# Layer norm scale and bias on VectorE, one silu per chunk and all returned chunks on ScalarE, in a two-half decoder layer

## The chip, the cores and the metric

The kernel runs on the eight cores of one Trainium2 chip. Each core computes one prompt request of 2048 tokens and sixteen sample requests of 8 tokens; no data passes between cores. The metric is the device time of the slowest core in microseconds, lower is better.

## The reference, cut to what matters

One decoder layer of four sub-layers, each between two RMS norms and added to the residual: a SwiGLU feed-forward, a token mixer, attention into 256 memory tokens, a second feed-forward. The change lies in the mixer's second half:

```python
glu = z_v * jax.nn.sigmoid(z_gate)
c, new_conv31 = causal_dwconv(glu, conv31_buf, p['conf_conv_w'], p['conf_conv_b'])
y_conf = jax.nn.silu(layernorm(c, p['conf_ln_g'], p['conf_ln_b']))
out = jnp.concatenate([y_lru, y_conf], axis=-1) @ p['w_out']

def layernorm(x, g, b):
    xf = x.astype(jnp.float32)
    xc = xf - jnp.mean(xf, axis=-1, keepdims=True)
    y = xc * lax.rsqrt(jnp.mean(xc * xc, axis=-1, keepdims=True) + EPS)
    return (y * g.astype(jnp.float32) + b.astype(jnp.float32)).astype(x.dtype)
```

The model has 1024 channels, so c has 8 chunks of 128 channels.

## The kernel before, in words

**Tiling.** Channels lie on the 128 partitions and tokens on the free axis. The tokens are cut into two halves, a and b, of three passes each (`si` 0 to 2): half a takes 384 prompt tokens in each pass, half b 256, 256 and 384, and 128 sample tokens ride in b's mixer in pass 0. So a tile is 128x384, but 128x256 in b's pass 1. Weights stream through a ring of 12 slabs of 512 KB, filled by DMAs that GpSimd issues in order as TensorE frees slots.

**Order.** Every engine runs one fixed list of instructions. Each stream of work (half a, half b, the recurrences, the long convolutions, memory, sample) is a generator; a string per engine, `TURNS`, written into the kernel, says which stream goes on next up to its following `yield`. Behind a `yield` stand waits on semaphores. An engine that waits holds up all that is later in its list, of the other half as well. Halves a and b are meant to fill each other's gaps on TensorE.

**The stage around the change.** The 31-wide convolution is done with its channels in another order: each tile is 4 groups of channels by a quarter of the tokens (`jn` = 96 columns, 64 in b's pass 1), and a partition's channel differs from group to group. When all 8 chunks of a half are convolved:
- `ln` unit: VectorE splits the sums over the chunks into two bf16 parts (L1296, L1298, the event `cq`), TensorE adds them up over the partitions (L704), ScalarE takes the mean (L988) and VectorE the variance (L1304, L1306), ScalarE makes 1/sigma by a logarithm and an exponential (L858, L860).
- `ls` units, chunk d = 0 to 7: VectorE subtracts the mean (L1312) and multiplies by 1/sigma (L1316), the event `t`. ScalarE applies scale, bias and silu in one activation per group, four in a chunk since scale and bias are a column per group (L1001), into `Gp`, which has two buffers. TensorE brings the chunk back to channel order with 16 small matmuls (L711, shown under its helper's line L553) into a PSUM bank (the event `back`). The bank is copied to `big` in bf16 (the event `conf`): by VectorE for even d (L1320), by ScalarE for odd d (L1007).
- `out` units, d = 0 to 7: 16 matmuls each (L722); the first eight of a chunk read the recurrence's part of `big`, the last eight the chunks just returned. Only out d = 0 waits for them.

In TensorE's list all eight `ls` units of half a come with nothing of b between them but b's `ln` unit (in passes 1 and 2 that is ahead of a's last two, in pass 0 behind the last). Half b's eight `ls` units come next, threaded between a's `out` units: in pass 0 the order is out 0, out 1, back 0, back 1, out 2, back 2 and 3, out 3, back 4 and 5, out 4, back 6 and 7, out 5. ScalarE's copies of the output chunks (L890, L891) stand between b's silus. In VectorE's list the end of b's recurrence (`mix_tail`, L1247 to L1285) stands between a's third and fourth chunk, and b's `cq` behind a's chunk 6 or 7.

Of the kernel before, what the change touches and what calls it, by code (L numbers as in the profile page):

```python
# [308 lines left out]
def build_program():  # L309
# [78 lines left out]
    with ExitStack() as st:  # L388
# [131 lines left out]
        def tensor_program(pe):  # L520
# [159 lines left out]
            def mixer(si, g):  # L680
# [25 lines left out]
                for d in range(8):  # L706
                    yield start(sid, si, "mx", "ls", d)
                    b = bank(("conf", si, sid, d), act_mix if d % 2 else dve_mix, "conf", si, sid, d)
                    pe.wait_ge(*act_mix("silu", si, sid, d))
                    for p in range(4):  # L710
                        ins = group(phases(b[:, :n])[:, p, :], [(back[:, p, 3 - f:131 - f], g.Gp[d % 2][:, f, :jn]) for f in range(4)])  # L711
                    ins.then_inc(*pe_mix.up("back", si, sid, d))
                for d in range(8):
# [5 lines left out]
                    for k in range(16):  # L719
                        if d == 0 and k >= 8:  # L720
                            pe.wait_ge(*(act_mix if k % 2 else dve_mix)("conf", si, sid, k - 8))
                        ins = pe.matmul(b[:, :n], sv[:, k, :], g.big[:, k, :n], start=(k == 0), stop=(k == 15))  # L722
# [125 lines left out]
        def scalar_program(act):  # L848
# [121 lines left out]
            def conv_square(si, g, c):  # L970
# [6 lines left out]
                act.activation(out=(g.sd if c else g.qsum)[:, :n], in_=g.c[c][:, :n], func=AF.Square).then_inc(*act_mix.up("csq", si, sid, c))  # L977

            def mixer(si, g):
                sid = g.sid  # L980
# [12 lines left out]
                for d in range(10):  # L993
                    if d < 8:
                        yield start(sid, si, "mx", "ls", d) - 1.0
                        tables(SILU)
                        act.wait_ge(*dve_mix("t", si, sid, d))
                        if d >= 2:
                            act.wait_ge(*pe_mix("back", si, sid, d - 2))
                        for f in range(4):  # L1000
                            ins = act.activation(out=g.Gp[d % 2][:, f, :jn], in_=groups(g.c[d][:, :n])[:, f, :], func=AF.Silu,  # L1001
                                                 bias=phased[:, 2, d, f:f + 1], scale=phased[:, 1, d, f:f + 1])
                        ins.then_inc(*act_mix.up("silu", si, sid, d))
                    if d >= 3 and d % 2:
                        yield end(sid, si, "mx", "ls", d - 2)
                        act.wait_ge(*pe_mix("back", si, sid, d - 2))
                        act.activation(out=by_phase(g.big[:, 6 + d, :n]), in_=phases(ps[bank_of["conf", si, sid, d - 2]][:, :n]), func=AF.Copy).then_inc(  # L1007
                            *act_mix.up("conf", si, sid, d - 2))
                yield from post(si, "mx", g, "out", lambda d: V("g_mix_post", d))
# [97 lines left out]
        def vector_program(dve):  # L1107
# [179 lines left out]
            def mixer(si, g):  # L1287
# [20 lines left out]
                for d in range(10):  # L1308
                    if d < 8:
# [5 lines left out]
                        dve.wait_ge(*dve_mix("t0", si, sid, d))  # L1315
                        dve.tensor_tensor(out=cg, in0=cg, in1=for_groups(g.rstd, jn), op=ALU.mult).then_inc(*dve_mix.up("t", si, sid, d))  # L1316
                    if d >= 2 and d % 2 == 0:
                        yield end(sid, si, "mx", "ls", d - 2)
                        dve.wait_ge(*pe_mix("back", si, sid, d - 2))
                        dve.tensor_copy(out=by_phase(g.big[:, 6 + d, :n]), in_=phases(ps[bank_of["conf", si, sid, d - 2]][:, :n])).then_inc(  # L1320
                            *dve_mix.up("conf", si, sid, d - 2))
                yield from post_add(si, "mx", g)
# [348 lines left out]
```

## Time and profile before

| | us |
|---|---|
| median of the two runs shown | 2147.84 (2124.35 and 2171.33) |
| profiled execution, its own time | 2117.15 |
| its span on the slowest core (core 7) | 2115.6 (other cores from 2099.6) |
| TensorE busy on matmuls | 1873.2 |
| ScalarE busy | 1053.1 |
| VectorE busy | 885.2 |
| 16 DMA engines, MB moved | 234.91 |

The profile is of one execution, on the core that took longest. Times are from the span's start. PE is TensorE's matmul, PEld its weight load, ACT ScalarE, DVE VectorE, POOL GpSimd. A buffer's number is left out of its name (`Gp_a` is either of two). The granted clock is the share of TensorE's full clock that it was given.

### The profile page before, as it was taken

To read this page: it belongs to the slowest core of one execution; us is meant where nothing else is said; L and a number is where in the kernel's file an instruction comes from. 1 tells how busy PE (TensorE), PEld (TensorE's weight loads), DVE (VectorE), ACT (ScalarE), POOL (GpSimd) and SP (SyncE) were. 2 spreads that over 40 slices of the span, in tenths; PEclk is the share of its full clock that TensorE was granted. 3 is DMA by queue.
4 is the path that set the end of the run, shared out by engine and by line. 5 is a ranking of instruction groups with operands and counts; after the bars stand their busy time and mean duration, and the time that the engine had idled before them with its cause. 6 is when DMAs were issued, how large, how long until landed. Compare 5 with 4: busy or idle time off the path is not lost.

```text
span 2115.6 us, 41692 instructions; the slowest of 8 cores (2099.6 to 2115.6 us)
## 1 busy us (share of the span) xinstructions
PE 1873.2 (89%) x14744; PEld 1211.6 (57%) x14744; DVE 885.2 (42%) x1989; ACT 1053.1 (50%) x2001; POOL 220.8 (10%) x421
## 2 busy tenths in 40 slices
PE   6999888769989989988859999999998985999996
PEld 3455465555657756756646556655655653655663
DVE  2220465874452052155774342033116668445213
ACT  2322467986633231246786641242134998765122
POOL 1111111100111120001110000000110110000100
PEclk9999999969989989989979999999998997999998
DMA  9698557734499999757864454566652665424641
GB/s 182 105 189 128 91 81 125 132 61 80 91 171 169 155 176 177 123 90 116 145 111 78 112 91 76 95 130 120 115 99 53 120 118 98 77 45 81 100 70 68
DMA packets 78072, 234.91 MB, mean 111 GB/s; under 512 B 8080, under 2 KB 25360, under 8 KB 77456
## 3 DMA queue, kind: packets, MB, share of 16 engines
q0 software_dynamic: 60048, 208.53, 59.0%
q1 hardware_dynamic: 17824, 23.71, 3.9%
q8 instruction: 126, 2.06, 0.4%
q14 instruction: 74, 0.61, 0.1%
HBM read 428.78 MB, written 13.38 MB: 209 GB/s over the span
## 4 chain that ended last, share of the span: by engine, by line
PE 67%; DVE 12%; ACT 8%; issue 5%; DMA 5%; DVEq 0%; POOL 0%; ACTq 0%; SPq 0%; POOLq 0%
PE ps L553 55%; PE ps L722 5%; ACT L855 2%; PE ps L659 2%; DMA ring<-wgu 2%; DVE x_b L1137 2%; DMA ring<-taps 2%; PE ps L575 1%; DVE yg_a L1118 1%; DVE yg_b L1135 1%; PE ps L568 1%; PE ps L647 1%; PE ps L636 1%; DVE TX_b L1265 1%; DMA ring<-wd 1%
## 5 line engine op out<-in xcount | busy, mean ns | idle before, releaser
L553 PE MATMUL ps<-yg_a,ring 128*128 128x384 bf16 x2976 | 522.7, 333 | 21.0 <-ACT TX_b L926 10.7
L553 PE MATMUL ps<-yg_b,ring 128*128 128x384 bf16 (+1 forms) x2976 | 456.9, 310 | 9.2 <-ACT TX_a L926 9.1
L553 PEld LDWEIGHTS ps<-yg_a,ring 128*128 128x128 bf16 x2976 | 295.5, 100 | 224.9 <-issue 46.3
L553 PEld LDWEIGHTS ps<-yg_b,ring 128*128 128x128 bf16 x2976 | 291.0, 98 | 154.3 <-issue 14.1
L553 PE MATMUL ps<-big_a,ring 128*128 128x384 bf16 x1248 | 214.5, 326 | 4.6 <-DMA ring<-wd 2.6
L855 ACT ACT_TABLE_LOAD x167 | 214.3, 1283 | 4.1 <-PEq L310 1.1
L553 PE MATMUL ps<-big_b,ring 128*128 128x384 bf16 (+2 forms) x1504 | 202.5, 286 | 5.5 <-DMA ring<-kTs 3.2
L1147 DVE TENSOR_TENSOR big_b<-Cp_b,ps 128x384 bf16<-128x384 f32 (+1 forms) x132 | 67.3, 510 | 311.4 <-PE ps L553 302.9
L907 ACT ACTIVATE Cp_a<-ps 128x384 f32<-128x384 f32 x132 | 64.8, 491 | 247.2 <-PE ps L553 234.1
L1147 DVE TENSOR_TENSOR big_a<-Cp_a,ps 128x384 bf16<-128x384 f32 x132 | 72.7, 554 | 245.1 <-PE ps L553 244.3
L553 PEld LDWEIGHTS ps<-big_a,ring 128*128 128x128 bf16 x1248 | 121.3, 98 | 83.9 <-issue 6.7
L553 PEld LDWEIGHTS ps<-big_b,ring 128*128 128x128 bf16 x1504 | 130.3, 98 | 67.7 <-issue 8.4
L907 ACT ACTIVATE Cp_b<-ps 128x384 f32<-128x384 f32 (+1 forms) x132 | 60.1, 455 | 216.7 <-PE ps L553 200.6
L890 ACT ACTIVATE sd_a<-ps 128x384 bf16<-128x384 f32 x96 | 47.3, 492 | 211.6 <-PE ps L553 189.2
L1135 DVE TENSOR_TENSOR yg_a<-yg_a,rstd_a 128x384 f32<-128x384 f32 x96 | 53.1, 553 | 215.2 <-ACT rstd_a L860 215.2
L1445 POOL DMA_DIRECT2D ring<-wgu x132 | 69.9, 537 | 583.3 <-PE ps L553 466.9
L890 ACT ACTIVATE sd_b<-ps 128x384 bf16<-128x384 f32 (+1 forms) x96 | 43.5, 453 | 104.6 <-PE ps L553 74.6
L553 PE MATMUL ps<-Gp_a,back_sb 128*128 128x96 bf16 x384 | 31.9, 265 | 44.7 <-ACT Gp_a L1001 44.7
L1445 POOL DMA_DIRECT2D ring<-taps x72 | 38.3, 536 | 316.7 <-PE ps L553 154.8
L722 PE MATMUL ps<-big_a,ring 128*128 128x384 bf16 x384 | 69.9, 338 | 0.6 <-ACT big_a L1007 0.6
L1445 POOL DMA_DIRECT2D ring<-wd x66 | 34.9, 529 | 303.8 <-PE ps L553 290.6
L722 PE MATMUL ps<-big_b,ring 128*128 128x384 bf16 (+1 forms) x384 | 59.3, 308 | 0.0
(265 smaller groups left out, 2420.1 us busy)
## 6 DMA issues: line engine op xcount, KB each, us to landing
ring<-wgu POOLq DMA_DIRECT2D x132, 512.0 KB, 10.7
ring<-wd POOLq DMA_DIRECT2D x66, 512.0 KB, 6.9
ring<-win POOLq DMA_DIRECT2D x48, 512.0 KB, 9.7
ring<-taps POOLq DMA_DIRECT2D x48, 512.0 KB, 8.5
ring<-wout POOLq DMA_DIRECT2D x24, 512.0 KB, 10.1
ring<-kTs POOLq DMA_DIRECT2D x16, 512.0 KB, 10.1
ring<-vs POOLq DMA_DIRECT2D x16, 512.0 KB, 12.6
ring<-taps POOLq DMA_DIRECT2D x24, 256.0 KB, 7.5
```

Of the source, the lines that this page charges most:

```text
L553: ins = pe.matmul(out, l, m, start=(k == 0), stop=(k == n - 1))
L568: pe.matmul(ps[g.stat][:, :n], ones[:, :], g.roll[:, d % 2, :n], start=(d == 0), stop=(d == 7)).then_inc(*pe_norm.up("ysum", si, tag, g.si ...
L575: ins = pe.matmul(out, w[:, k, :], g.hT[:, k, :n], start=(k == 0), stop=(k == 7))
L659: ins = pe.matmul(bv[:, f, 0:m], w, g.Y[c % 2][:, f, o:o + m], start=(o == 0), stop=(o == NTAP - 1))
L722: ins = pe.matmul(b[:, :n], sv[:, k, :], g.big[:, k, :n], start=(k == 0), stop=(k == 15))
L855: act.preload_act_table_set(fits[0])
L890: act.activation(out=g.roll[:, d % 2, :n], in_=src, func=AF.Square).then_inc(*act_norm.up("ysq", si, tag, sid, d))
L907: act.activation(out=g.Cp[j % 2][:, :n], in_=ps[bank_of["gate", si, tag, sid, j]][:, :n], func=AF.Silu).then_inc(*act_ffn.up("silu", si, t ...
L1135: dve.tensor_tensor(out=g.yg[:, d, :n], in0=g.yg[:, d, :n], in1=g.rstd[:, :n], op=ALU.mult).then_inc(*dve_norm.up("ygr", si, tag, sid, d))
L1137: dve.tensor_tensor(out=g.x[:, d, :n], in0=xb[:, d, :n], in1=g.yg[:, d, :n], op=ALU.add).then_inc(*dve_norm.up("x", si, tag, sid, d))
L1147: dve.tensor_tensor(out=g.big[:, j, :n], in0=g.Cp[j % 2][:, :n], in1=ps[bank_of["up", si, tag, sid, j]][:, :n], op=ALU.mult).then_inc(*dve ...
L1445: pool.dma_start(out=ring[n % NRING][:, :src.shape[1]], in_=src).then_inc(slab_in[n % NRING].sem, 16)
```

## The change

VectorE applies the layer norm's scale and bias to the whole chunk with two more tensor_tensor passes, each waiting for the one before (`P(name, d, jn)` spreads a column per group over the tokens by a stride of zero). ScalarE takes the silu of all four groups in one activation without scale and bias, and copies all eight returned chunks: chunk d-2 right behind silu d for even d, and chunk 6 and 7 together at the end. VectorE copies none; its `yield` stays, so the turns of all engines are as before. TensorE and the DMAs do what they did.

```diff
--- before.py
+++ after.py
@@ -705,7 +705,7 @@
                 ins.then_inc(*pe_mix.up("ln", si, sid))
                 for d in range(8):
                     yield start(sid, si, "mx", "ls", d)
-                    b = bank(("conf", si, sid, d), act_mix if d % 2 else dve_mix, "conf", si, sid, d)
+                    b = bank(("conf", si, sid, d), act_mix, "conf", si, sid, d)
                     pe.wait_ge(*act_mix("silu", si, sid, d))
                     for p in range(4):
                         ins = group(phases(b[:, :n])[:, p, :], [(back[:, p, 3 - f:131 - f], g.Gp[d % 2][:, f, :jn]) for f in range(4)])
@@ -718,7 +718,7 @@
                         pe.wait_ge(*dve_mix("ylru", si, sid, 7))
                     for k in range(16):
                         if d == 0 and k >= 8:
-                            pe.wait_ge(*(act_mix if k % 2 else dve_mix)("conf", si, sid, k - 8))
+                            pe.wait_ge(*act_mix("conf", si, sid, k - 8))
                         ins = pe.matmul(b[:, :n], sv[:, k, :], g.big[:, k, :n], start=(k == 0), stop=(k == 15))
                     ins.then_inc(*pe_norm.up("y", si, "mx", sid, d))
                     freed((sid, si, "mx", "out", d), [(si, "mx", "out", d)], pe_norm)
@@ -976,6 +976,12 @@
                     act.wait_ge(*dve_mix("qsum", si, sid, c - 1))
                 act.activation(out=(g.sd if c else g.qsum)[:, :n], in_=g.c[c][:, :n], func=AF.Square).then_inc(*act_mix.up("csq", si, sid, c))
 
+            def unsorted(si, g, d):
+                n = n_in(g.sid, si, "mx")
+                act.wait_ge(*pe_mix("back", si, g.sid, d))
+                act.activation(out=by_phase(g.big[:, 8 + d, :n]), in_=phases(ps[bank_of["conf", si, g.sid, d]][:, :n]), func=AF.Copy).then_inc(
+                    *act_mix.up("conf", si, g.sid, d))
+
             def mixer(si, g):
                 sid = g.sid
                 n = n_in(sid, si, "mx")
@@ -997,15 +1003,14 @@
                         act.wait_ge(*dve_mix("t", si, sid, d))
                         if d >= 2:
                             act.wait_ge(*pe_mix("back", si, sid, d - 2))
-                        for f in range(4):
-                            ins = act.activation(out=g.Gp[d % 2][:, f, :jn], in_=groups(g.c[d][:, :n])[:, f, :], func=AF.Silu,
-                                                 bias=phased[:, 2, d, f:f + 1], scale=phased[:, 1, d, f:f + 1])
-                        ins.then_inc(*act_mix.up("silu", si, sid, d))
+                        act.activation(out=g.Gp[d % 2][:, :, :jn], in_=groups(g.c[d][:, :n]), func=AF.Silu).then_inc(*act_mix.up("silu", si, sid, d))
+                        if d >= 2 and d % 2 == 0:
+                            unsorted(si, g, d - 2)
                     if d >= 3 and d % 2:
                         yield end(sid, si, "mx", "ls", d - 2)
-                        act.wait_ge(*pe_mix("back", si, sid, d - 2))
-                        act.activation(out=by_phase(g.big[:, 6 + d, :n]), in_=phases(ps[bank_of["conf", si, sid, d - 2]][:, :n]), func=AF.Copy).then_inc(
-                            *act_mix.up("conf", si, sid, d - 2))
+                        if d == 9:
+                            unsorted(si, g, 6)
+                        unsorted(si, g, d - 2)
                 yield from post(si, "mx", g, "out", lambda d: V("g_mix_post", d))
 
             def attention(si, g):
@@ -1313,12 +1318,14 @@
                         if d == 0:
                             dve.wait_ge(*act_norm("lnrstd", si, "ln", sid))
                         dve.wait_ge(*dve_mix("t0", si, sid, d))
-                        dve.tensor_tensor(out=cg, in0=cg, in1=for_groups(g.rstd, jn), op=ALU.mult).then_inc(*dve_mix.up("t", si, sid, d))
+                        dve.tensor_tensor(out=cg, in0=cg, in1=for_groups(g.rstd, jn), op=ALU.mult).then_inc(*dve_mix.up("t1", si, sid, d))
+                        dve.wait_ge(*dve_mix("t1", si, sid, d))
+                        dve.tensor_tensor(out=cg, in0=cg, in1=P("conf_ln_g", d, jn), op=ALU.mult).then_inc(*dve_mix.up("t2", si, sid, d))
+                        dve.wait_ge(*dve_mix("t2", si, sid, d))
+                        dve.tensor_tensor(out=cg, in0=cg, in1=P("conf_ln_b", d, jn), op=ALU.add).then_inc(*dve_mix.up("t", si, sid, d))
                     if d >= 2 and d % 2 == 0:
                         yield end(sid, si, "mx", "ls", d - 2)
-                        dve.wait_ge(*pe_mix("back", si, sid, d - 2))
-                        dve.tensor_copy(out=by_phase(g.big[:, 6 + d, :n]), in_=phases(ps[bank_of["conf", si, sid, d - 2]][:, :n])).then_inc(
-                            *dve_mix.up("conf", si, sid, d - 2))
+                        pass
                 yield from post_add(si, "mx", g)
 
             def attention(si, g):
```

## Rows read from the trace of the kernel before

**Rows 1.** Busy time by stretch: a's `ls` units, pass 0 to 2, then b's.

```profile
core 7: us, PE busy (x) PEld busy (x) DVE busy (x) ACT busy (x) POOL busy (x), PEclk, DMA share, GB/s
443.41:465.04 21.63, 11.86 (x145) 10.68 (x146) 18.15 (x38) 18.49 (x41) 0.00 (x0) 0.58 0.20 39
1086.88:1105.86 18.98, 11.35 (x144) 10.35 (x145) 16.81 (x36) 17.42 (x42) 0.00 (x0) 0.55 0.58 117
1773.70:1794.56 20.86, 10.79 (x144) 9.83 (x145) 18.19 (x36) 18.29 (x42) 0.00 (x0) 0.66 0.11 22
465.04:486.45 21.41, 19.96 (x216) 13.81 (x214) 12.39 (x22) 21.01 (x50) 0.00 (x0) 0.99 0.01 2
1105.86:1137.77 31.91, 28.92 (x267) 18.12 (x264) 8.42 (x19) 23.80 (x57) 0.00 (x0) 0.89 0.00 1
1794.56:1817.81 23.25, 23.11 (x232) 15.72 (x230) 11.57 (x19) 22.45 (x52) 0.00 (x0) 0.95 0.01 2
```

**Rows 2.** Timeline of VectorE, `ls` units of pass 0: start, us, what.

```profile
443.41 0.55 DVE L1312 TENSOR_TENSOR yg_a<-yg_a,csum_a 128x384 f32<-128x384 f32 x1
444.06 0.56 DVE L1316 TENSOR_TENSOR yg_a<-yg_a,rstd_a 128x384 f32<-128x384 f32 x1
444.54 0.55 DVE L1312 TENSOR_TENSOR yg_a<-yg_a,csum_a 128x384 f32<-128x384 f32 x1
...
446.80 0.55 DVE L1247 SCALAR_TENSOR_TENSOR TX_b<-TX_b 128x384 f32<-128x384 f32 x1
...
451.02 1.01 DVE L1320 CAST big_a<-ps 128x384 bf16<-128x384 f32 x1
451.82 0.59 DVE L1312 TENSOR_TENSOR yg_a<-yg_a,csum_a 128x384 f32<-128x384 f32 x1
...
460.12 0.56 DVE L1316 TENSOR_TENSOR TX_a<-TX_a,rstd_a 128x384 f32<-128x384 f32 x1
...
461.99 0.56 DVE L1298 TENSOR_TENSOR Cp_b<-qsum_b,Cp_b 128x384 bf16<-128x384 f32 x1
...
467.81 0.56 DVE L1316 TENSOR_TENSOR yg_b<-yg_b,rstd_b 128x384 f32<-128x384 f32 x1 [0.97 <-ACT rstd_b L860]
```

**Rows 3.** Timeline of ScalarE, the same stretch.

```profile
453.23 1.54 ACT L1001 ACTIVATE Gp_a<-yg_a,phased_sb 128x96 bf16<-128x96 f32 x4 [1.51 <-DVE yg_a L1316]
454.68 1.03 ACT L1007 ACTIVATE big_a<-ps 128x384 bf16<-128x384 f32 x1
455.43 2.94 ACT L1001 ACTIVATE Gp_a<-big_a,phased_sb 128x96 bf16<-128x96 f32 x8
...
464.05 1.03 ACT L1007 ACTIVATE big_a<-ps 128x384 bf16<-128x384 f32 x1 [0.77 <-PE ps L553]
```

**Rows 4.** Timeline of TensorE, pass 0, from a's first back to out 5.

```profile
448.23 2.87 PE L553 MATMUL ps<-Gp_a,back_sb 128*128 128x96 bf16 x32 [10.49 <-ACT Gp_a L1001]
...
464.40 0.84 PE L553 MATMUL ps<-Cp_b,alike 128*128 128x96 bf16 x8
...
465.04 5.62 PE L722 MATMUL ps<-big_a,ring 128*128 128x384 bf16 x32
...
486.45 2.76 PE L722 MATMUL ps<-big_a,ring 128*128 128x384 bf16 x16
```

**Rows 5.** Timeline of TensorE, pass 1, out 0 to out 1.

```profile
1109.03 0.32 PE L722 MATMUL ps<-big_a,ring 128*128 128x384 bf16 x1 [0.56 <-ACT big_a L1007]
1111.78 1.01 PE L553 MATMUL ps<-Gp_b,back_sb 128*128 128x64 bf16 x16 [2.42 <-ACT Gp_b L1001]
1112.60 5.17 PE L722 MATMUL ps<-big_a,ring 128*128 128x384 bf16 x16
```

**Rows 6.** Line L1001: who waited for it, us and times.

```profile
  PE ps L553: 48.2, 21
```

**Rows 7.** Timeline, the nearest rows to the new instructions: VectorE L1228, ScalarE L977.

```profile
440.44 0.55 DVE L1228 SCALAR_TENSOR_TENSOR TX_b<-ps,phased_sb 128x384 f32<-128x384 f32 x1
...
451.21 0.51 ACT L977 ACTIVATE sd_b<-TX_b 128x384 f32<-128x384 f32 x1
```

## Prediction, made before the result was known

> **What bounds the kernel now.** I began with the page's busy table, which names TensorE as the busiest engine, and then asked where TensorE itself stands idle near the change. The table of stretches [rows 1] answers it: in each pass a's eight returned chunks take 19 to 22 us (21.63, 18.98, 20.86), in which TensorE is busy 11 to 12 us, at 0.55 to 0.66 of its clock. In b's eight the picture is another: TensorE is busy 19.96 of 21.41 us, 28.92 of 31.91 and 23.11 of 23.25. So a stage of a lasts as long as VectorE and ScalarE take to hand over the chunks, and a stage of b as long as TensorE's own work. In a's stages VectorE is busy 18.15 of 21.63, 16.81 of 18.98 and 18.19 of 20.86 us, ScalarE 18.49, 17.42 and 18.29. Neither has much to spare. The list of who waited for the silus gives 48.2 us [rows 6], and read by itself it accuses ScalarE. But 10.5 us of it is one wait ahead of the first chunk of a pass [rows 4], which is the way through the variance, and further on ScalarE itself stood 1.51 us waiting for L1316 [rows 3]. VectorE's timeline shows what drives the stage: its instructions follow each other without a pause from 443.41 on, with b's recurrence among them [rows 2].
>
> **VectorE, what is added.** A step that waits for the one before starts 0.65 us after it (443.41 to 444.06), one that doesn't 0.48 us after it (444.06 to 444.54) [rows 2]. A chunk before: 0.65 + 0.48 = 1.13 us. After: three dependent steps and one free, 3 x 0.65 + 0.48 = 2.43 us, so +1.30 us a chunk. The new passes are not in the trace. The nearest row is L1228, which reads the same kind of spread column, at 0.55 us [rows 7], as long as the passes L1312 and L1316, so I take their steps. The lower bound is 0.48 us for each new step, +0.96 a chunk, if its wait costs nothing.
>
> **VectorE, what is removed.** Each copy of an even chunk took its engine 0.80 us (451.02 to 451.82) [rows 2]. Three of the four of a half stand ahead of chunk 7.
>
> **ScalarE.** Four activations took 0.36 us each in a row (8 in 2.94, the last of them lasting some 0.45), about 1.44 us a chunk [rows 3]. One of 384 columns lasts about 0.51 us, as L977 does [rows 7], and lets the next in after some 0.43: -1.0 us a chunk. Four more copies come in a half, at 0.75 us each (454.68 to 455.43) [rows 3]. Per stage 8 x 1.0 - 4 x 0.75 = 5 us less. Only what stands behind VectorE's last chunk counts for the time.
>
> The page "ScalarE: Activation LUTs" of the Trainium skill (Step-by-step, "Free affine") says that scale and bias are applied inside the activation, which speaks against taking them out. The same page (What ACT_TABLE_LOAD costs) has a fixed part per activation with a charge for each pointer operand; by it I estimate 452 ns for 96 columns with both pointers and 506 ns for 384 with none, close to the 1.54 us that four take [rows 3] and to L977's 0.51 [rows 7]. By its table of rules multiplications and additions belong on VectorE, which as a forecast would be the first rival below.
>
> **Pass 0, half a.** I walk VectorE's list from 443.41 with the new steps. Chunks 0 to 2 end at 450.70, b's recurrence piece takes 4.22 us (446.80 to 451.02) and goes to 454.92, chunks 3 and 4 to 459.78, one step of b's sums, chunks 5 and 6, another step, chunk 7: VectorE is free at 468.01 where it was at 460.60, +7.4. In short: 8 x 1.30 = 10.4, less 3 x 0.80 for the copies, less 0.6 for short pauses that fill. b's `cq` follows and ends at 469.97 instead of 462.55 [rows 2]. TensorE's next work behind a's last chunk is b's `ln` unit. Its second part began at 464.40 [rows 4], 1.85 us after its `cq` was there, since a's last chunk held it; so 1.8 of the 7.4 us are hidden, and it begins at 469.97. Out 0 follows 0.64 us behind, at 470.6 instead of 465.04: +5.6. ScalarE's last copies (silu 7 at 468.1, then chunks 5, 6, 7) are done at 471.0, and out 0 reads them only behind its first eight matmuls, so four copies more cost nothing here. The first copy of each pair lies under VectorE's next chunk.
>
> **Pass 0, half b.** VectorE had 12.39 us of work in 21.41 [rows 1]. It gains 8 x 1.30 - 4 x 0.80 = 7.2, which would fit, but the pace tells: TensorE takes two chunks of b in each 4.1 us (out 2.76 and two returns of 0.68), VectorE now gives two in 4.86. The multiplication by b's 1/sigma, at 467.81 [rows 2], comes at 473.4. With three more steps for the first chunk (1.8) and 7 x 2.43 the last one is ready at 492.3, has its silu at 492.7 and is returned at 493.4, where out 5 starts, 6.9 us behind 486.45 [rows 4]. So this half adds 1.3, and pass 0 costs 6.9.
>
> **Pass 1.** VectorE's chunk 7 is late by 8 x 1.30 less 2.4 for the copies and, with fewer pauses to fill than in pass 0, some 0.3: +7.7. There b's `ln` comes before a's last two chunks and 1/sigma of b stands in ScalarE's list before a's last copy. Out 0's last matmul waited 0.56 us for that copy, and the first return of b 2.42 us for the first silu [rows 5]. On that way lie silu 7 and b's first silu, each 1.0 us shorter, and one copy more, 0.75: 7.7 - 2.0 + 0.75 = 6.4; walking it I get 6.0. I take 6.2. Here a wait is added that was none: out 0's last two matmuls wait for copies 6 and 7, and b's return is queued behind them on TensorE, but ScalarE's list is late for that return by as much. Half b then costs nothing: its tiles are 256 wide and an out chunk of 2.76 us lies between each two returns.
>
> **Pass 2.** Order as in pass 1, tiles as in pass 0; the same walk gives out 0 and out 1 finished 6.4 us late, and half b's returns keep within TensorE's pace: 6.4.
>
> **Given back later?** The DMAs move nothing during b's stages (share 0.00 to 0.01 [rows 1]): the ring is full, and its slots come free with TensorE's progress, so a delay here moves all that follows. I find no pool of slack.
>
> **The clock.** Out 1 of pass 1 took 5.17 us for 16 matmuls, at half clock (1.2 instead of 2.4 GHz), after a pause of 2.42 [rows 5]; at full clock it is 2.76 [rows 4]. With gaps of 1.5 us and more between a's returns the first two out chunks of each pass can fall to that. Between none and all: pass 1 has one already, so up to 5 x 2.4 = 12 us. TensorE's pattern of short returns between waits was there before, and two of three passes recovered, so I take the lower part: one more chunk, 2.4 us.
>
> **The sum.** 6.9 + 6.2 + 6.4 = 19.5, with the clock 21.9; 2117.15 + 21.9 = 2139. The profiled execution is 0.3% under the faster of the two runs shown and 1.4% (30.7 us) under their median; the high end takes in that gap. With the low bound of the steps, 0.34 us less on each of a's 24 chunks and b's 1.3 gone, it is 9.5 less, 2130. With all of the clock it is 2149.
>
> **Rivals.**
> - *ScalarE set the stage.* Then its 5 us less in each stage of a are won, 3 x 5.0: 2102. For it: 48.2 us of waits on the silus [rows 6]. Against it: ScalarE's own wait for L1316 [rows 3] and a VectorE without a pause [rows 2].
> - *The delay is absorbed.* Some later wait of TensorE for weights takes a part, at most that of passes 0 and 1: 2117 + 6.4 to 19.5, so 2124 to 2136. Against it: the idle DMAs.
> - *Slower by over 2%.* The mechanism is TensorE's clock in b's stages. Half b now waits between returns, and where the granted clock (0.99, 0.89, 0.95 [rows 1]) falls to half, each of the 6 to 8 out chunks of half a there costs 2.4 us more, 14 to 19 us a pass. It decides from 23 us of it, ten chunks out of some twenty: 2160 and, if all go, 2117 + 19.5 + 48 = 2185. Against it: b's new pauses are under 1 us and in pass 0 alone.
>
> **How the numbers follow.** Chances: as forecast 0.62, absorbed 0.18, ScalarE 0.08, slower by the clock 0.12. About 2% is what a measurement of this kernel can tell from no change. Range: from 2116, under the absorbed case (2124) and some way towards the ScalarE case (2102), to the forecast with all of the clock, 2149, plus most of the median's 30.7 us: 2172. Faster by over 2% would need 42 us of gain, twice what all stages could give: 0.02. Slower by over 2%: 0.11. Within: 0.87.
>
> **What the profile after would show.** VectorE's four steps of a chunk 2.43 us apart; a's stages 6 to 7 us longer with TensorE's idle time up by that; ScalarE waiting for the last VectorE step, not TensorE for a copy; the silu at 0.51 us, 48 of them; b's stages of passes 1 and 2 as long as before. I am wrong if the spread-column passes last longer than 0.56 us, if steps wait less than 0.65, or if the granted clock of b's stages falls.

## The result, and the profile after

The changed kernel takes 2144.96 us (median of 39 runs; the kernel before 2125.57, 38 runs, in the same sessions). The ratio is 1.0088, with a 95% interval of 1.0066 to 1.0110: 19 us slower (14 to 23). The medians are over all executions, the ratio leaves out those in which half of the chip was slower at a lower granted clock. The profiled execution took 2144.41 us, and its cores' spans have a mean of 2132.2 us where those of before had 2108.95, so +23.3. The mean granted clock of a core fell from 0.942-0.945 to 0.933-0.937.

From the head and the busy table of the page after (core 4):

```profile
span 2142.5 us, 41738 instructions; the slowest of 8 cores (2116.5 to 2142.5 us)
PE 1881.6 (88%) x14742; PEld 1213.4 (57%) x14744; DVE 915.9 (43%) x2061; ACT 1029.0 (48%) x1881; POOL 220.8 (10%) x421
```

VectorE is busy 915.9 us, where before it was 885.2; ScalarE 1029.0, where it was 1053.1. One engine gained 31 us of work and the other lost 24: summed over the span the change looks almost neutral. Where the work went, and not its sum, makes the 19 us, as the experiments show.

Busy time by stretch on core 7, the same stretches and columns as [rows 1] (a's `ls` units of pass 0 to 2, then b's):

```profile
core 7: us, PE busy (x) PEld busy (x) DVE busy (x) ACT busy (x) POOL busy (x), PEclk, DMA share, GB/s
431.71:459.98 28.27, 12.59 (x144) 11.33 (x145) 23.57 (x50) 14.82 (x21) 0.00 (x0) 0.50 0.15 25
1077.73:1104.19 26.46, 12.31 (x145) 10.93 (x145) 22.10 (x48) 13.47 (x22) 0.00 (x0) 0.50 0.30 47
1776.02:1804.32 28.30, 12.75 (x145) 11.32 (x146) 23.77 (x48) 13.79 (x21) 0.00 (x0) 0.50 0.13 21
459.98:483.35 23.37, 20.06 (x215) 13.80 (x213) 17.67 (x34) 16.42 (x29) 0.00 (x0) 1.00 0.01 2
1104.19:1132.62 28.43, 28.22 (x266) 17.69 (x263) 12.56 (x31) 18.20 (x36) 0.00 (x0) 0.92 0.01 2
1804.32:1828.20 23.88, 23.88 (x232) 15.95 (x230) 16.69 (x31) 19.21 (x32) 0.00 (x0) 0.91 0.01 2
```

A's stages went from 21.63, 18.98 and 20.86 us to 28.27, 26.46 and 28.30: +6.6, +7.5, +7.4. In them VectorE is busy 5.4, 5.3 and 5.6 us longer, ScalarE 3.7 to 4.5 us shorter, and TensorE only 0.7 to 2.0 longer. The granted clock is 0.50 in all three, the lower of its two levels throughout, where it was 0.55 to 0.66. B's stages are longer by 2.0 in pass 0, 3.5 shorter in pass 1 and 0.6 longer in pass 2. A wait that moves ahead of the boundary between the two stretches shortens the second, so they have to be read together: +8.6, +4.0 and +8.1 us from the start of a's to the end of b's.

Timeline of VectorE, pass 0, core 7 (answers [rows 2]):

```profile
431.71 0.55 DVE L1317 TENSOR_TENSOR yg_a<-yg_a,csum_a 128x384 f32<-128x384 f32 x1
432.37 0.56 DVE L1321 TENSOR_TENSOR yg_a<-yg_a,rstd_a 128x384 f32<-128x384 f32 x1
433.03 0.56 DVE L1323 TENSOR_TENSOR yg_a<-yg_a,phased_sb 128x384 f32<-128x384 f32 x1
433.69 0.56 DVE L1325 TENSOR_TENSOR yg_a<-yg_a,phased_sb 128x384 f32<-128x384 f32 x1
434.17 0.55 DVE L1317 TENSOR_TENSOR yg_a<-yg_a,csum_a 128x384 f32<-128x384 f32 x1
...
456.09 0.56 DVE L1325 TENSOR_TENSOR TX_a<-TX_a,phased_sb 128x384 f32<-128x384 f32 x1
...
462.77 0.56 DVE L1321 TENSOR_TENSOR yg_b<-yg_b,rstd_b 128x384 f32<-128x384 f32 x1 [0.98 <-ACT rstd_b L860]
...
481.30 0.56 DVE L1325 TENSOR_TENSOR TX_b<-TX_b,phased_sb 128x384 f32<-128x384 f32 x1
```

A chunk takes 434.17 - 431.71 = 2.46 us, three dependent steps of 0.66 and a free one of 0.48. From its first instruction of the stage to the one that follows chunk 7 (b's sums, at 456.56) VectorE needs 24.85 us.

Timeline of ScalarE in the same stage (answers [rows 3]):

```profile
436.80 0.52 ACT L1006 ACTIVATE Gp_a<-yg_a 128x384 bf16<-128x384 f32 x1 [1.43 <-DVE yg_a L1325]
439.32 0.53 ACT L1006 ACTIVATE Gp_a<-yg_a 128x384 bf16<-128x384 f32 x1 [1.99 <-DVE yg_a L1325]
...
456.80 0.52 ACT L1006 ACTIVATE Gp_a<-TX_a 128x384 bf16<-128x384 f32 x1 [1.48 <-DVE TX_a L1325]
457.23 2.80 ACT L982 ACTIVATE big_a<-ps 128x384 bf16<-128x384 f32 x3
```

The one silu lasts 0.52 us, and ahead of each but the first ScalarE now stands 1.0 to 2.0 us idle for the last VectorE pass. Timeline of TensorE, pass 0 (answers [rows 4]), then pass 1 from out 0 to out 1 (answers [rows 5]) and out 0 and 1 of pass 2:

```profile
435.52 1.44 PE L553 MATMUL ps<-Gp_a,back_sb 128*128 128x96 bf16 x16 [9.97 <-ACT Gp_a L1006]
...
457.46 1.44 PE L553 MATMUL ps<-Gp_a,back_sb 128*128 128x96 bf16 x16 [1.49 <-ACT Gp_a L1006]
458.70 0.84 PE L553 MATMUL ps<-sd_b,alike 128*128 128x96 bf16 x8
459.34 0.84 PE L553 MATMUL ps<-Cp_b,alike 128*128 128x96 bf16 x8
459.98 5.46 PE L722 MATMUL ps<-big_a,ring 128*128 128x384 bf16 x32
...
467.87 0.84 PE L553 MATMUL ps<-Gp_b,back_sb 128*128 128x96 bf16 x16 [1.00 <-ACT Gp_b L1006]
...
1104.19 4.99 PE L722 MATMUL ps<-big_a,ring 128*128 128x384 bf16 x16
1109.39 0.63 PE L553 MATMUL ps<-Gp_b,back_sb 128*128 128x64 bf16 x16 [0.21 <-ACT Gp_b L1006]
1109.85 2.76 PE L722 MATMUL ps<-big_a,ring 128*128 128x384 bf16 x16
...
1804.32 7.40 PE L722 MATMUL ps<-big_a,ring 128*128 128x384 bf16 x32
```

The last return of a is released by its silu at 457.46, and the path ran VectorE (its last pass ends at 456.65), silu, return, `ln`, out 0. Last, who waited for the last VectorE pass L1325, on core 4 (us, times):

```profile
  ACT Gp_a L1006: 31.0, 20
  ACT Gp_b L1006: 10.4, 14
```

TensorE's waits for the silus went from 48.2 us [rows 6] to 63.4 on core 7, and behind them stand these 41 us (39.6 on core 7) in which ScalarE had nothing to do. The list of waits still names ScalarE; one step further back it is VectorE.

**A yardstick for the experiments.** I call "the block" of a pass the time from the end of a's mean sums on TensorE (the `alike` matmuls of a) to the start of b's first out chunk, read from TensorE's timeline on each of the 8 cores of the profiled execution and averaged. Before it is 51.8, 55.4 and 52.3 us in the three passes, 159.5 in sum; after 60.5, 61.0 and 60.3, 181.8. That is +22.3, against +23.3 in the mean span and 14 to 23 in the timed runs: the block holds the loss. How sharp is it? The sum of one core lies between 157.5 and 161.5 before and between 181.2 and 182.5 after, and one kernel profiled in two sessions gave means of 146.2 and 146.7. A difference of 1 or 2 us in it shows little.

### The profile page after: what moved, and what is told of

It reads as the page before. It is cut to its first block, busy times and chain, and to the rows that moved or that the text cites. A ratio compares the mean times of both kernels' runs of the same rounds, so it can differ in the third digit from the quotient of the medians.

```text
span 2142.5 us, 41738 instructions; the slowest of 8 cores (2116.5 to 2142.5 us)
## 1 busy us (share of the span) xinstructions
PE 1881.6 (88%) x14742; PEld 1213.4 (57%) x14744; DVE 915.9 (43%) x2061; ACT 1029.0 (48%) x1881; POOL 220.8 (10%) x421
## 4 chain that ended last, share of the span: by engine, by line
PE 66%; DVE 13%; ACT 7%; DMA 6%; issue 6%; DVEq 1%; POOL 0%; ACTq 0%; SPq 0%; POOLq 0%
PE ps L553 55%; PE ps L722 4%; DMA ring<-wgu 3%; PE ps L659 2%; ACT L855 2%; PE ps L575 2%; DMA ring<-taps 2%; DVE x_b L1142 1%; PE ps L568 1%; DVE yg_b L1140 1%; DVE yg_a L1123 1%; PE ps L647 1%; PE ps L636 1%; PE ps L562 1%; DVE TX_b L1270 1%
## 5 line engine op out<-in xcount | busy, mean ns | idle before, releaser
L553 PEld LDWEIGHTS ps<-Gp_a,back_sb 128*128 128x128 bf16 x384 | 30.2, 139 | 63.9 <-issue 63.9
```

What stands on the lines that cost most here:

```text
L553: ins = pe.matmul(out, l, m, start=(k == 0), stop=(k == n - 1))
```

## The experiments

All use the kernel before or after with the edit shown. The block is given as the sum of three passes, with its difference to before (159.5).

**Copies only.** The kernel after, without its two passes and with the four silus of before: ScalarE evicts all returned chunks, nothing else changes.

```diff
-    act.activation(out=g.Gp[d % 2][:, :, :jn], in_=groups(g.c[d][:, :n]), func=AF.Silu)...
+    for f in range(4):
+        ins = act.activation(..., func=AF.Silu, bias=phased[:, 2, d, f:f + 1], scale=phased[:, 1, d, f:f + 1])
...
-    dve.tensor_tensor(out=cg, in0=cg, in1=P("conf_ln_g", d, jn), op=ALU.mult)...
-    dve.tensor_tensor(out=cg, in0=cg, in1=P("conf_ln_b", d, jn), op=ALU.add)...
```

> The kernel before with one part of the change alone: ScalarE makes all returned-chunk copies, the four silus of a chunk with scale and bias stay on ScalarE, VectorE gets no new pass. VectorE theory (VectorE's list sets a's stages, so only its two new passes cost): VectorE is 2.4 us a stage shorter, but ScalarE then has 8 x (1.44 + 0.75) = 17.5 us of silus and copies and becomes the bound; from a's first mean subtraction to out 0 in pass 0 about 21.6 to 23 us (before 21.6), in all 0 to 5 us slower. Copies theory (the loss of the change comes from putting all copies behind the silus on ScalarE): about 6 us a pass slower, some 19 in all.

Measured: ratio 1.0045 (0.9989 to 1.0101), which cannot be told from 1; block 166.7, +7.2, more than the 0 to 5 us of the VectorE theory and far from the 19 of the other. Out 0 starts nearly where it did before (28.1, 25.4 and 26.0 us into the block; before 27.6, 24.8, 26.0), so 1.0 us is lost in a's stages and 6.2 in b's, of which the expectation said nothing. ScalarE in b's stage of pass 0 (core 0):

```profile
470.54 1.54 ACT L1007 ACTIVATE Gp_b<-yg_b,phased_sb 128x96 bf16<-128x96 f32 x4
471.97 1.02 ACT L982 ACTIVATE big_b<-ps 128x384 bf16<-128x384 f32 x1
472.73 1.50 ACT L1007 ACTIVATE Gp_b<-yg_b,phased_sb 128x96 bf16<-128x96 f32 x4
474.12 1.02 ACT L982 ACTIVATE big_b<-ps 128x384 bf16<-128x384 f32 x1
474.87 0.59 ACT L890 ACTIVATE sd_a<-ps 128x384 bf16<-128x384 f32 x1
475.35 0.57 ACT L891 ACTIVATE yg_a<-ps,vecs_sb 128x384 f32<-128x384 f32 x1
475.80 1.54 ACT L1007 ACTIVATE Gp_b<-big_b,phased_sb 128x96 bf16<-128x96 f32 x4
```

It has no pause: two silus, two copies and one out chunk's eviction make 475.80 - 470.54 = 5.26 us, while TensorE's own work for the same is 4.1. On TensorE this shows as waits of up to 0.98 us for a silu, one in each two chunks. The copies alone cost about 7 us of block, nearly all by a slower ScalarE in b's stages. (Some 0.7 of it is clock: out 1 of pass 1 took 4.4 us or more on six cores, before on three.)

**Passes only.** The kernel before with the scale and bias on VectorE and one silu; the copies stay shared.

```diff
-    for f in range(4):
-        ins = act.activation(..., func=AF.Silu, bias=..., scale=...)
+    act.activation(out=g.Gp[d % 2][:, :, :jn], in_=groups(g.c[d][:, :n]), func=AF.Silu)...
...
+    dve.tensor_tensor(out=cg, in0=cg, in1=P("conf_ln_g", d, jn), op=ALU.mult)...
+    dve.tensor_tensor(out=cg, in0=cg, in1=P("conf_ln_b", d, jn), op=ALU.add)...
```

> The kernel before with the other part alone: VectorE applies scale and bias in two more passes, one silu a chunk, the copies shared between VectorE and ScalarE as before. VectorE theory: VectorE has 10.4 us more in each stage and loses none of its copies; from a's first mean subtraction to out 0 in pass 0 about 30.5 us (before 21.6, with the whole change 28.3), and b's stages of passes 0 and 2 run at 2.46 + 0.4 = 2.86 us a chunk; about 14 + 8.5 + 13.5 = 36 us slower than before, ratio 1.017. Copies theory: ScalarE is relieved and nothing is added to it, so no slower than before.

Measured: ratio 1.022 (1.0187 to 1.0254; four runs); block 192.1, +32.6, where 36 was expected. VectorE now has the copies as well (core 0):

```profile
473.49 0.56 DVE L1317 TENSOR_TENSOR yg_b<-yg_b,phased_sb 128x384 f32<-128x384 f32 x1
473.96 1.01 DVE L1321 CAST big_b<-ps 128x384 bf16<-128x384 f32 x1
474.77 0.59 DVE L1309 TENSOR_TENSOR yg_b<-yg_b,csum_b 128x384 f32<-128x384 f32 x1
```

474.77 - 473.96 = 0.81 us each, as before. Moving the four copies of a half to ScalarE is therefore worth 192.1 - 181.8 = 10.3 us once VectorE carries the passes, though by itself it costs 7.2. The sign of a part depends on which engine the others have loaded.

**Without scale and bias.** The kernel after without its two passes (the layer norm's scale and bias are left out), one silu, all copies on ScalarE.

```diff
-    dve.tensor_tensor(out=cg, in0=cg, in1=P("conf_ln_g", d, jn), op=ALU.mult)...
-    dve.tensor_tensor(out=cg, in0=cg, in1=P("conf_ln_b", d, jn), op=ALU.add)...
```

> The changed kernel without the two new VectorE passes; the layer norm's scale and bias are left out of the computation. One silu a chunk, all copies on ScalarE. VectorE theory: VectorE's list is 2.4 us shorter than before in each stage and ScalarE's 5 us, so out 0 comes 2 to 2.5 us earlier than before in each pass, 6 to 8 us faster in all (ratio 0.996 to 0.997), and the passes are worth the whole distance of some 25 us to the changed kernel. Copies theory: the loss stays, ratio near 1.008. ScalarE-set-the-stage theory: 5 us a stage, 15 us faster.

Measured: ratio 0.9941 (0.9887 to 0.9996); block 145.5, -14.0. So the passes cost 181.8 - 145.5 = 36.3 us and the rest of the change gains 14.0. The VectorE theory had said 6 to 8, and 14.0 is near the 15 of the theory that ScalarE set the stage; by this run alone the two are not told apart. The kernel with one silu and shared copies, below, does that. TensorE, core 7, a's stage of pass 0 from its second wait on:

```profile
451.92 6.55 PE L553 MATMUL ps<-Gp_a,back_sb 128*128 128x96 bf16 x80 [1.86 <-ACT Gp_a L1006]
...
459.02 5.36 PE L722 MATMUL ps<-big_a,ring 128*128 128x384 bf16 x32
```

Five returns run without a wait between them: 80 matmuls in 6.55 us, where after there is a pause ahead of every one.

**Half a only, half b only.** The change applied to one half and the code of before to the other (the same condition stands at the copies, the silus and TensorE's waits):

```diff
+    last = sid == "a"      # "b" in the second kernel
+    dve.tensor_tensor(out=cg, in0=cg, in1=for_groups(g.rstd, jn), op=ALU.mult).then_inc(*dve_mix.up("t1" if last else "t", si, sid, d))
+    if last:
         ...
```

> The change for half a alone (passes, one silu, all copies on ScalarE); half b's chunks are handled as in the kernel before. VectorE theory: the loss lies in a's stages, where TensorE has nothing else: out 0 late by 6.6, 6 and 7.5 us in the three passes and nothing further in b's stages, 18 to 20 us in all, nearly all of the change's loss. A theory by which both halves share the loss, since they get the same instructions: about half of it, 9 us.

> The change for half b alone; half a's chunks are handled as in the kernel before. VectorE theory: a's stages as before; b's stage of pass 0 paced by VectorE's 2.46 us a chunk, 2 us longer from out 0 to b's first out chunk; passes 1 and 2 the same or up to 2 us shorter. In all within 2 us of the kernel before, ratio 0.999 to 1.001. With the half-a kernel, whose stage block is 21.5 us longer over three passes, the two should add up to the change's 22.3. Theory that both halves share the loss: about 10 us slower.

Measured: half a 1.0163 (1.0078 to 1.0249; four runs, hence the width), block 181.0, +21.5; half b 1.0023 (0.9975 to 1.0070), block 160.9, +1.4 (pass 0 +2.0, pass 1 -0.7, pass 2 +0.2). The loss belongs to half a, and the two parts add up to 22.9 where the whole change has 22.3. In b's stages TensorE has out chunks of 2.76 us between the returns, and but for pass 0 VectorE's longer list fits under them.

**One silu, copies shared.** The kernel before with one silu per chunk and no scale and bias (left out here too), nothing new on VectorE.

```diff
-    for f in range(4):
-        ins = act.activation(..., func=AF.Silu, bias=..., scale=...)
+    act.activation(out=g.Gp[d % 2][:, :, :jn], in_=groups(g.c[d][:, :n]), func=AF.Silu)...
```

> The kernel before with one silu a chunk instead of four, copies shared as before, no new passes; the layer norm's scale and bias are left out. It parts the gain of the previous kernel without scale and bias (stage block from a's mean sums to b's first out chunk 14 us shorter over three passes) into the shorter silu and the copies taken off VectorE. VectorE theory as it stood at the prediction (only VectorE's list matters): a's stage as long as before but for short pauses, 0 to -1 us a pass. Revised theory (VectorE's list paces the chunks, but the last chunk's silu, 1.0 us shorter, and b's first one lie on the way behind it): -1.5 to -2 us at out 0 and some -2 to -3 a pass over the block, -6 to -9 in all. ScalarE theory: nearly all of the 14 us.

Measured: ratio 0.9966 (0.9939 to 0.9992); block 152.4, -7.1. A faster ScalarE alone is worth 7 us: it is in the chain too. Its last silu of a stage lies on the way to out 0 and is 1.0 us shorter; out 0 comes 1.3, 1.1 and 0.7 us earlier in its pass. The other 4.0 us come in b's stages, some 0.8 of them by clock (out 1 of pass 1 was slow on one core and before on four). Even before, VectorE's next copy waited a little for a return, and so for ScalarE (core 7):

```profile
458.62 1.02 DVE L1320 CAST big_a<-ps 128x384 bf16<-128x384 f32 x1 [0.37 <-PE ps L553]
```

With the kernel without scale and bias this splits the gain: -7.1 for the silus, a further 145.5 - 152.4 = -6.9 when the copies leave VectorE as well. Up to out 0, which is a's stages alone, the split is another: -3.1 for the silus and a further -9.3 for the copies, where VectorE's lists got 3 x 3 x 0.80 = 7.2 us shorter ahead of chunk 7. There VectorE is the larger part.

**Return in order.** The kernel before, with TensorE writing the returned chunk to its bank in the final order, so that the copies read and write without a stride.

```diff
-    ins = group(phases(b[:, :n])[:, p, :], ...)
+    ins = group(by_phase(b[:, :n])[:, p, :], ...)
...
-    act.activation(out=by_phase(g.big[:, 6 + d, :n]), in_=phases(ps[...][:, :n]), func=AF.Copy)...
+    act.activation(out=g.big[:, 6 + d, :n], in_=ps[...][:, :n], func=AF.Copy)...
```

> The kernel before with TensorE writing the returned chunk into PSUM in token order (stride of four), so that the copies read and write contiguous columns. The copies should last about 0.50 us instead of 1.01, and take their engine about 0.5 us (VectorE) and 0.4 (ScalarE) instead of 0.80 and 0.75. Theory that the slow part of a copy is its stride: 1 to 2 us a pass faster, 3 to 6 in all, ratio 0.997 to 0.999, if TensorE's strided writes cost nothing. Rival: a matmul that writes with a stride lasts longer, which would show as a longer back unit than 0.84 us at full clock, and takes the gain back.

Measured: ratio 1.0033 (1.0001 to 1.0064); block 167.2, +7.7, where 3 to 6 us less had been expected; the rival written down beside it, longer matmuls, came true. The copies did get short. The two forms of copy, all of core 0 (ns min/median/max):

```profile
L1007 ACT ACTIVATE big_a<-ps x12: 463/467/490, 451.5 to 1795.7; 128x384 bf16<-128x384 f32 x12
L1320 DVE CAST big_a<-ps x12: 549/558/559, 448.2 to 1792.6; 128x384 bf16<-128x384 f32 x12
```

0.47 and 0.56 us where they took 1.03 and 1.01 [rows 2, 3]. But the returns got long. First this kernel (core 0), then the kernel before (core 7), two returns of b each, the out chunks around both at full clock:

```profile
472.53 2.80 PE L553 MATMUL ps<-Gp_b,back_sb 128*128 128x96 bf16 x32
```

```profile
476.35 1.52 PE L553 MATMUL ps<-Gp_b,back_sb 128*128 128x96 bf16 x32
```

The price moved from the two copying engines to TensorE, which bounds b's stages: out 0 starts as before (-0.1 us in sum), and all of the loss is behind it. In clock it even gave something back: out 1 of pass 1 took 2.79 to 2.80 us on all eight cores, where before it took 5.15 to 5.28 on three.

**Silu at the return.** VectorE makes only the normalized value and writes it for TensorE; the copy behind the return becomes the silu, and there the layout has scale and bias as one column per chunk. No silu instruction and no pass of its own is left. VectorE now waits for the return of the chunk two before, since it writes the buffer that TensorE reads.

```diff
+    "conf_ln_g", "conf_ln_b"]     # added to the vectors kept as columns
...
-    pe.wait_ge(*act_mix("silu", si, sid, d))
+    pe.wait_ge(*dve_mix("t", si, sid, d))
...
-    act.activation(out=by_phase(...), in_=phases(...), func=AF.Copy)...
+    act.activation(out=by_phase(...), in_=phases(...), func=AF.Silu, scale=V("conf_ln_g", d), bias=V("conf_ln_b", d))...
...
-    dve.tensor_tensor(out=cg, in0=cg, in1=for_groups(g.rstd, jn), op=ALU.mult)...   # and the two passes
+    if d >= 2:
+        dve.wait_ge(*pe_mix("back", si, sid, d - 2))
+    dve.tensor_tensor(out=g.Gp[d % 2][:, :, :jn], in0=cg, in1=for_groups(g.rstd, jn), op=ALU.mult)...
```

> Scale, bias and silu moved behind the return: VectorE writes the normalized chunk in bf16, TensorE returns it to channel order, and ScalarE's copy out of PSUM becomes one activation with silu, scale and bias, which are then a column per partition. Nothing is left out. VectorE has two passes and no copy, ScalarE one activation a chunk. By the revised theory VectorE's list is as in the kernel without scale and bias (whose block was 14 us shorter over three passes), and one hand-over less lies behind the last chunk: the block 15 to 20 us shorter than before, about 2100 us, ratio 0.990 to 0.994. Rival: VectorE now has to wait for the return of the chunk two before, and ScalarE's activation out of PSUM with a strided output and a bias lasts 1.0 us; if that chain paces, the block is no shorter than 10 us.

> The kernel with silu, scale and bias at the return, once more beside the kernel before and the one above, for a narrower interval: ratio 0.989 to 0.994 as in the first measurement (0.991). If it were a chance of those executions, nearer to 1.

Measured: ratio 0.9910 (0.9875 to 0.9944) and, the same kernel in another session, 0.9932 (0.9904 to 0.9959); block 146.2 and 146.7, -13.3 and -12.8. It is the only kernel here that is faster than both and computes everything. It loads ScalarE's function tables 167 times (1.28 us each), as the kernels before and after do, so that is not where the gain comes from. The end of a's stage in pass 0, core 0, all engines in order of time:

```profile
454.06 3.47 ACT L984 ACTIVATE big_a<-ps,vecs_sb 128x384 bf16<-128x384 f32 x3 [0.38 <-PE ps L554]
454.69 0.56 DVE L1320 TENSOR_TENSOR Gp_a<-TX_a,rstd_a 128x384 bf16<-128x384 f32 x1 [0.17 <-DVE TX_a L1314]
...
455.39 0.84 PE L554 MATMUL ps<-Gp_a,back_sb 128*128 128x96 bf16 x16 [0.18 <-DVE Gp_a L1320]
...
457.62 1.14 PE L723 MATMUL ps<-big_a,ring 128*128 128x384 bf16 x6
```

TensorE waits for VectorE directly and starts 0.14 us behind its end (454.69 + 0.56 = 455.25, then 455.39). The last hand-over through ScalarE (silu, then return) is gone. The block is less short than the 15 to 20 us expected. In passes 1 and 2 ScalarE makes b's 1/sigma, with its two table loads, ahead of a's last two returned chunks, and out 0 waits for them (pass 1, core 7):

```profile
1091.66 0.32 PE L723 MATMUL ps<-big_a,ring 128*128 128x384 bf16 x1 [2.17 <-ACT big_a L984]
```

No run here has another order of these.

**Four small operations for the two passes.** The kernel after, with scale and bias as columns per group in one instruction each: one step in the chain and not two, but four instructions.

```diff
-    dve.tensor_tensor(out=cg, in0=cg, in1=P("conf_ln_g", d, jn), op=ALU.mult)...
-    dve.tensor_tensor(out=cg, in0=cg, in1=P("conf_ln_b", d, jn), op=ALU.add)...
+    for f in range(4):
+        ins = dve.tensor_scalar(out=cg[:, f, :], in0=cg[:, f, :], scalar1=phased[:, 1, d, f:f + 1], scalar2=phased[:, 2, d, f:f + 1],
+                                op0=ALU.mult, op1=ALU.add)
```

> The changed kernel with its two new VectorE passes of 384 columns replaced by four instructions of 96 columns, one a group, each multiplying by the scale column and adding the bias column; nothing is left out. It changes only how long VectorE works on a chunk. VectorE theory: the block's length follows VectorE's time per chunk. The nearest rows are the small copies of 96 to 128 columns at 0.17 to 0.25 us, which let the next in after 0.1 to 0.2 us; four of them take 0.5 to 0.9 us where the two passes take 1.33, so a chunk goes from 2.46 to between 1.6 and 2.0 us and the block is 10 to 20 us shorter than with the change as it is (22.3 us longer than before), 2 to 12 us longer than before, ratio 1.001 to 1.005. Any theory by which the loss comes from ScalarE's copies or from moving work between halves: no shorter.

Measured: ratio 1.0073 (1.0043 to 1.0102); block 176.0, +16.5, which is 5.8 under the kernel after, where 10 to 20 had been expected with a chunk of 1.6 to 2.0 us. VectorE, core 0:

```profile
443.11 0.55 DVE L1317 TENSOR_TENSOR yg_a<-yg_a,csum_a 128x384 f32<-128x384 f32 x1
443.77 0.56 DVE L1321 TENSOR_TENSOR yg_a<-yg_a,rstd_a 128x384 f32<-128x384 f32 x1
444.44 1.05 DVE L1324 TENSOR_SCALAR yg_a<-yg_a,phased_sb 128x96 f32<-128x96 f32 x4
445.40 0.55 DVE L1317 TENSOR_TENSOR yg_a<-yg_a,csum_a 128x384 f32<-128x384 f32 x1
```

A chunk takes 445.40 - 443.11 = 2.29 us, against 2.46 in the kernel after: the small operations follow each other at 0.24 us, not at the 0.1 to 0.2 expected. 0.17 us on a's 24 chunks is 4.1, and with b's eight of pass 0, where VectorE sets the pace too, 5.4: the block gave back 5.8, 4.4 of it up to out 0. The timed ratio alone could not tell this from the kernel after (1.0088); the block, whose change has the size that the shorter list gives, carries it.

## Why the prediction was right or wrong, by its steps

**The step that failed: the sum's base.** The prediction built 2117.15 + 21.9 = 2139 on the one profiled execution. It noted that this lay 30.7 us under the median of the two runs shown, took that gap into the range and left the forecast where it was. The added 21.9 us had the right size (19, 14 to 23; profiled +23.3), but the forecast came to stand below the 2147.84 shown for the kernel before, so by its two numbers it told of a gain where its own working told of a loss. With 38 runs the kernel before has 2125.57: the profiled execution was 8 us under it, and of the 38 runs only three took longer than the slower one shown, 2171.33, so the median of two stood for little. 2125.57 plus 21.9 is 2147, against 2144.96 measured. A difference has to be added to the same kind of number that it will be compared with.

**VectorE sets a's stages: right, and shown from two sides.** With the passes taken out the block is 36.3 us shorter; with them 0.17 us a chunk shorter, it is 5.8 shorter, where 4.1 to 5.4 follow from the step. A chunk took 2.46 us against 2.43 and the list 24.85 us to chunk 7 against 24.6 (443.41 to 468.01). The passes lasted 0.558 us, as the nearest row had promised. The section "The TRN2 errata" of the Trainium skill's page "VectorE: DVE Perf Modes" gives (N + 151) / 0.96 ns for an fp32 tensor_tensor addition, by which I estimate 557 for 384 columns; the trace agrees.

**ScalarE: sizes right, its part in the chain not.** The silu lasts 0.52 us against 0.51, and ScalarE waits for L1325 ahead of it, as forecast. The estimate by the Trainium skill's page "ScalarE: Activation LUTs" (What ACT_TABLE_LOAD costs) was 506 ns; the measured 524 decides. But the rival "ScalarE set the stage" was put aside on one wait of ScalarE and on a VectorE "without a pause", which had one (the 0.37 us above), and the kernel with nothing but shorter silus gained 7.1 us of block, half of the 15 that this rival would have given, 3.1 of them up to out 0. Both engines lay in the chain of the kernel before: VectorE by its length, ScalarE by its last silu and by handing over each return. The prediction's terms counted this only in passes 1 and 2, where silus of 1.0 us less went off the sum.

**A rule on where such work belongs.** That multiplications and additions belong on VectorE and not on ScalarE, by the Trainium skill's page "ScalarE: Activation LUTs" (Rules for kernel authors), speaks for the change; the runs speak against it here. The kernel that has scale and bias in an activation that is needed anyway is at 0.9910 and 0.9932, the one that has them on VectorE at 1.0088. What the same page of the Trainium skill says under "Free affine" (Step-by-step), that scale and bias are applied inside the activation, was the one that held.

**The terms of the sum.** By pass; the mean is of the blocks, core 7 is of the stretches of the two tables, which start at VectorE's first instruction and not at the end of a's mean sums (by blocks core 7 has 9.1, 3.8 and 8.0):

| | predicted | mean of 8 cores | core 7 |
|---|---|---|---|
| pass 0 | 6.9 | 8.7 | 8.6 |
| pass 1 | 6.2 | 5.6 | 4.0 |
| pass 2 | 6.4 | 8.0 | 8.1 |
| clock | 2.4 | in the passes | in the passes |
| sum | 21.9 | 22.3 | 20.7 |

In pass 0 1.0 of the missing 1.7 us stands at out 0 on core 7 already (the stage grew 6.64 against 5.6). Three things make it: the returns ran at half clock, 1.24 us from the last one's start to the next work behind it (457.46 to 458.70) where the prediction had 0.68 for one, though [rows 4] had shown a's at this clock, 32 matmuls in 2.87; the `ln` unit was held by that return and not by its `cq`; and each step of VectorE was 0.66 and not 0.65. The other 0.7 is half b, 1.96 against 1.3. In pass 2, out 0 and out 1 took 7.40 us together where they had taken 6.44 in the trace before, 1.0 us of clock.

In pass 1 the clock's term had the wrong sign. Out 0 now runs nearly all at half clock, 4.99 us in one piece, without the wait for copies 6 and 7 that the prediction had put ahead of its last two matmuls, but the first return of b behind it was waiting for its silu anyway and stands 0.21 us where it stood 0.56 and 2.42 at two places [rows 5]; it starts 6.8 us later into the pass than before (31.66 us against 24.90 from the start of a's stage). Out 1, 5.17 us at half clock before [rows 5], is back at 2.76: that and the shorter return give back 2.8, and 4.0 are left. Only some of the cores had had this slow out 1 (before, it took 5.15 to 5.28 us on three cores, whose blocks of pass 1 were 57.3, 3.81 on a fourth, 55.6, and 2.76 on the others, 53.7 to 54.5), so the mean is 5.6. On core 7 the clock of the out chunks came to -2.8 in pass 1, +1.0 in pass 2 and -0.2 in pass 0 (5.46 against 5.62), some -2 us where +2.4 was forecast, and the rest to 22.7 where 19.5 was. The sum agreed because these two misses cancel; that is luck.

**Copies on ScalarE: hidden, as predicted, but only by the shorter silu.** With four silus they cost 7.2 us of block, 6.2 of it in b's stages, which the prediction had not looked at as a term of its own.

**Half b costs almost nothing: right.** Alone it adds 1.4 us against 1.3, all told, though the pieces are 2.0 in pass 0, where 1.3 was forecast, and -0.7 in pass 1, where nothing was.

**The rivals.** The delay was not absorbed: the block grew by 22.3 and the mean span by 23.3. The clock of b's stages fell in pass 2 alone (1.00, 0.92, 0.91 against 0.99, 0.89, 0.95), by 1.0 us of out chunks, so the case of over 2% did not come; the waits there were up to 1.0 us.

**Left open.** The block does not hold all of every difference. The change of the median core over the executions that the ratio rests on agrees with the block's within 0.7 us for five of the ten measurements. It lies about 3 us lower for copies only (4.0 against 7.2), without scale and bias (-17.3 against -14.0), one silu (-10.4 against -7.1) and return in order (4.8 against 7.7). For the silu at the return it was -19.2 against -13.3 the first time and -13.5 against -12.8 the second. Where this comes from no run here tells.

## What to carry to other kernels

When a stage is a pipeline through two engines, compare the list of each engine per item with the stage's own length, and follow a wait one step further back than the row that names it: here TensorE waited for ScalarE, which waited for VectorE. Before moving an elementwise step to the engine with the lower busy share, ask whether an instruction that must run anyway, elsewhere on the way, can take it as an operand; that gave 0.991 and 0.993 where the move gave 1.009. And add a predicted difference to the number that it will be compared with, not to the execution that happened to be profiled.

## What the runs showed of the hardware that had not been expected

- A matmul that writes its bank with a stride of four floats takes about twice as long: 32 matmuls of 96 columns in 2.80 us where 32 that write without a stride took 1.52, both between out chunks at the full clock. The duration is shown, the cause is not.
- The strided bf16 output is what makes the copies dear (the bank is read without a stride in both forms): 1.03 us on ScalarE and 1.01 on VectorE with it, 0.47 and 0.56 without.
- Four small VectorE operations of 96 columns took 0.96 us from the first to what follows them (444.44 to 445.40), about 0.24 from one to the next, hardly less than the 1.14 us of two dependent passes over 384 with their wait (433.03 to 434.17).
- An activation that reads the bank, takes scale and bias as columns and writes with the stride lasted 1.21 us, about 0.2 more than the plain copy of the same shape (1.02): here scale, bias and silu together cost that much, where the silu alone as an instruction lasted 0.52.
